# One load queue, reordered mixing evictions, and a last weight unit in column halves, in an eight-core hybrid encoder layer

**Profile.** One profiled execution on the slowest core, in us unless ns is written; L12 is line 12 of the kernel. 1 busy time (PEld: TensorE's weight loads), 2 busy tenths in 40 slices (PEclk: granted clock), 3 DMA queues, 4 the chain that ended last, 5 costly groups with the idle time before them and its releaser, 6 DMA issues.

```text
span 715.6 us, 7886 instructions; the slowest of 8 cores (709.2 to 715.6 us)
## 1 busy us (share of the span) xinstructions
PE 702.1 (98%) x2963; PEld 517.6 (72%) x2963; DVE 395.8 (55%) x606; ACT 245.7 (34%) x313; POOL 235.0 (33%) x103
## 2 busy tenths in 40 slices
PE   7999999999999999999999899999999999999996
PEld 4788888888888888888887666777767555565664
DVE  4396546455464552111122936779643677887894
ACT  4442222222222212222122244524322445655583
POOL 0446444445444453434335335334432000000000
PEclk8999999999999999999999999999999999999998
DMA  8523223222332323333332364552766299999992
GB/s 247 175 88 119 89 88 118 87 90 89 88 114 83 92 82 84 104 94 93 94 95 89 102 206 156 183 167 98 236 191 249 74 330 333 333 327 344 320 335 88
DMA packets 32901, 113.98 MB, mean 159 GB/s; under 512 B 4320, under 2 KB 4928, under 8 KB 32864
## 3 DMA queue, kind: packets, MB, share of 16 engines
q1 hardware_dynamic: 30752, 109.81, 47.5%
q10 hardware_dynamic: 2112, 3.67, 1.7%
HBM read 112.38 MB, written 1.18 MB: 159 GB/s over the span
## 4 chain that ended last, share of the span: by engine, by line
PE 94%; DVE 3%; DMA 1%; issue 1%; ACT 1%; DVEq 0%; SPq 0%; ACTq 0%
PE bank L632 91%; DMA raw<-f1i 1%; PE bank L698 1%; PE bank L876 0%; DVE hO L1233 0%; DVE xf L1216 0%; PE bank L845 0%; ACT wH L958 0%; PE bank L837 0%; DVE xf L1215 0%; DVE wL L1132 0%; DVE sqsum L1145 0%; DVE vtmp L1329 0%; DVE gv L1392 0%; DVE osum L1226 0%
## 5 line engine op out<-in xcount | busy, mean ns | idle before, releaser
L626 POOL TENSOR_TENSOR wL<-raw,wH 128x1024 fp32r<-128x1024 f32 (+1 forms) x97 | 232.4, 2402 | 304.2 <-ACT wH L958 304.0
L958 ACT ACTIVATE wH<-raw 128x1024 fp32r<-128x1024 f32 (+1 forms) x167 | 172.1, 1044 | 216.3 <-PE bank L632 133.2
L632 PE MATMUL bank<-hH,wH 128*128 128x512 f32 (+2 forms) x472 | 189.8, 405 | 2.7 <-ACT hH L986 2.6
L632 PE MATMUL bank<-hL,wH 128*128 128x512 f32 (+2 forms) x472 | 184.2, 394 | 0.0
L632 PE MATMUL bank<-hH,wL 128*128 128x512 f32 (+1 forms) x464 | 182.2, 396 | 0.0
L632 PEld LDWEIGHTS bank<-hH,wH 128*128 128x128 f32 (+1 forms) x472 | 90.0, 191 | 27.2 <-ACT hH L986 3.7
L632 PEld LDWEIGHTS bank<-hL,wH 128*128 128x128 f32 (+1 forms) x472 | 89.5, 190 | 22.4 <-issue 1.5
L632 PEld LDWEIGHTS bank<-hH,wL 128*128 128x128 f32 x464 | 88.6, 191 | 20.8
L1132 DVE TENSOR_TENSOR wL<-raw,wH 128x1024 fp32r<-128x1024 f32 x70 | 83.6, 1223 | 24.0 <-ACT wH L958 22.9
L632 PE MATMUL bank<-wH,hO 128*96 128x512 f32 x204 | 72.3, 437 | 0.2 <-DVE wL L1132 0.2
L632 PE MATMUL bank<-hidH,wH 128*128 128x512 f32 x176 | 69.8, 396 | 0.0
(11 more groups left out here) (239 smaller groups left out, 667.0 us busy)
## 6 DMA issues: line engine op xcount, KB each, us to landing
raw<-mix SPq DMA_DIRECT2D x74, 512.0 KB, 5.5
raw<-f SPq DMA_DIRECT2D x66, 512.0 KB, 16.2
raw<-f1i SPq DMA_DIRECT2D x44, 512.0 KB, 3.6
raw<-f1o SPq DMA_DIRECT2D x16, 448.0 KB, 3.3
raw<-f1o SPq DMA_DIRECT2D x8, 512.0 KB, 3.5
xT<-x ACTq DMA_DIRECT2D x2, 512.0 KB, 8.2
xT<-x SPq DMA_DIRECT2D x2, 512.0 KB, 12.9
tab<-table ACTq DMA_DIRECT2D x1, 674.5 KB, 7.1
```

The lines of the kernel that those rows point to most:

```text
L626: pool.tensor_tensor(low[:, 0:n], raw[RAW_SLOT[u][0]][:, 0:n], high[:, 0:n].bitcast(F32), ALU.subtract).then_inc(s_low_pool, 1)
L632: return pe.matmul(out, lhsT, rhs, start=start, stop=stop, skip_group_check=True)
L958: act.activation(wH[s][:, 0:n], raw[RAW_SLOT[u][0]][:, 0:n], ACT.Copy).then_inc(s_wH, 1)
```

**Old kernel.**

| what | value |
|---|---|
| median of 3 runs | 715.6 us (715.29 to 716.31) |
| profiled execution, its own time | 717.47 us |
| span of its slowest core (core 6) | 715.6 us; the others 709.2 to 712.7 us |
| mean granted clock, core 6 / the others | 0.976 / 0.982 to 0.995 |
| PE, DVE, ACT, POOL busy | 98%, 55%, 34%, 33% |
| chain that ended last | PE 94%, DVE 3%, DMA 1%, issue 1%, ACT 1% |
| first weight part (ACT `wH`) starts | 10.32 us, after waiting 7.37 us for DMA |
| last PE matmul ends | 708.97 us |
| DMA share, 5 to 20 us | 0.97, 1.00, 1.01 in three windows of 5 us |

**Reference program.**

```python
def half_swiglu(x, norm_g, w_in, w_out):
    h = rmsnorm(x, norm_g)
    gate, up = jnp.split(h @ w_in, 2, axis=-1)
    return x + 0.5 * ((jax.nn.silu(gate) * up) @ w_out)
...
def token_mixing(x, norm_g, w_in, w_gate_up, b_gate, gla_norm_g, sinks,
                 w_br_gla, w_br_swa, w_out, state_gla=None, cache_k=None, cache_v=None):
    h = rmsnorm(x, norm_g)
    gq, gk, gv, gr, glr, sq, sk, sv, gate_gla, gate_swa = in_projection(h, w_in)
    q, k, v, la = gla_features(gq, gk, gv, glr, w_gate_up, b_gate)
    ...                                    # GLA recurrence -> o_gla, s_gla
    ...                                    # sliding-window attention -> o_swa, caches
    merged = jax.nn.sigmoid(gate_gla) * (o_gla @ w_br_gla) + jax.nn.sigmoid(gate_swa) * (o_swa @ w_br_swa)
    return x + merged @ w_out, s_gla, k_keep, v_keep

x = half_swiglu(x, *ffn1); x = token_mixing(x, *mix); x = half_swiglu(x, *ffn2); y = rmsnorm(x, norm_final)
```

**Modification.** The opening loads all go through one queue in a new order, and unit 0 is loaded, split into `wH` and `wL`, and used in two halves. `first_blocks` is reordered by pairs of feature tiles, with 6 warming steps where there were 7. After `F1O` the squares are summed over partitions (`norm(1)`) behind `GLR` and not behind `SK`; ScalarE copies `xf`; VectorE evicts `GLR`, `SK`, `SV` and `XI 0` before it makes `hO` (the new step `HO`); and the first own queries `SQ0.*` come behind `GK1` in the list. The last weight unit is multiplied in two halves of its columns, the first into the block's bank and the second into `norm_bank`. The final norm sums the squares in three pieces, the gain row is multiplied ahead of the scale, and the two halves of the output are scaled and stored by two engines. The declarations of the new semaphores and three new columns of `small` (`xsum`, `xsq_last`, `mean_first`) are left out below.

```diff
--- before.py
+++ after.py
@@ -91,9 +91,9 @@
     def u(*names_and_steps):
         o.extend(("u", n) if isinstance(n, str) else n for n in names_and_steps)
 
-    u("GLR0", "SK0", ("RS", 0), "SV0", ("XI", 0))
-    u("GK0", ("XI", 1), ("VK", 0), ("LG", 0), "SQ0.0", ("SP", 0), "SQ0.1", "SQ0.2")
-    u("GK1", "SQ0.3", ("LA", 0), ("LG", 1), ("DE", 0), ("SP", 1), "SQ1.0", ("QT", 0), "SQ1.1", ("KD", 0))
+    u("GLR0", ("RS", 0), "SK0", "SV0", ("XI", 0), ("HO", 0))
+    u("GK0", ("XI", 1), ("VK", 0), ("LG", 0))
+    u("GK1", ("SP", 0), "SQ0.0", "SQ0.1", "SQ0.2", "SQ0.3", ("LA", 0), ("LG", 1), ("DE", 0), ("SP", 1), "SQ1.0", ("QT", 0), "SQ1.1", ("KD", 0))
     u("GK2", "SQ1.2", "SQ1.3", ("LA", 1), ("LG", 2), ("DE", 1), ("SP", 2), ("PT", 0), "GQ0.0", ("QT", 1), ("KD", 1))
     u("GK3", ("LA", 2), ("LG", 3), "GQ0.1", ("DE", 2), ("SP", 3), ("PT", 1), ("SC", 0), "GQ0.2", ("SC", 1), ("EX", 0),
       "GQ0.3", ("KD", 2))
@@ -122,7 +122,7 @@
 MIX_UNITS = [n for kind, n in MIX_ORDER if kind == "u"]
 FULL = ("GLR", "GK", "GV")
 WINDOWED = ("SK", "SV")
-NO_BLOCK = ("RS", "VO", "OH", "GM", "SP", "LA", "DE", "KD", "EX", "GP", "GE", "GX", "OQ", "GN", "TH", "NM", "GO")
+NO_BLOCK = ("RS", "HO", "VO", "OH", "GM", "SP", "LA", "DE", "KD", "EX", "GP", "GE", "GX", "OQ", "GN", "TH", "NM", "GO")
 TWO_BLOCKS = ("VT", "OX")
 
 
@@ -232,7 +232,7 @@
 RAW, RAW_GROWN = 4, (4, 3, 2, 2)
 WPARTS, WPARTS_LATE = 4, 2
 AHEAD, AHEAD_LATE, AHEAD_DVE = 3, 5, 3
-FIRST, WARM = 5, 7
+FIRST, WARM = 5, 6
 
 
 def slots(grow, none=()):
...
@@ -594,17 +601,21 @@
                     sp.wait_ge(*emptied(*FREED_BY[grown], 2 if FREED_BY[grown][0] in TWO_BLOCKS else 1))
                 sp.dma_start(raw[s][:, 0:n], src).then_inc(s_raw[s], 16)
 
+            def load_x(i):
+                sp.dma_start(xT[:, 2 * i:2 * i + 2, :], x_in[:, 2 * i:2 * i + 2, :]).then_inc(s_x[i], 16)
+
             sp.dma_start(vec[:, :], vectors).then_inc(s_vec, 16)
-            load(0)
+            sp.dma_start(raw[0][:, 0:UC // 2], w_f1i[0][:, 0:UC // 2]).then_inc(s_half_raw, 16)
+            load_x(0)
+            sp.dma_start(raw[0][:, UC // 2:UC], w_f1i[0][:, UC // 2:UC]).then_inc(s_raw[0], 16)
             load(1)
-            for i in range(2, KD // 2):
-                sp.dma_start(xT[:, 2 * i:2 * i + 2, :], x_in[:, 2 * i:2 * i + 2, :]).then_inc(s_x[i], 16)
+            for i in range(1, KD // 2):
+                load_x(i)
             for u in range(2, N_UNITS):
                 load(u)
 
-            for q in range(NB):
-                sp.wait_ge(s_y, q + 1)
-                sp.dma_start(o_y[:, q * BC:(q + 1) * BC], xt[:, q * BC:(q + 1) * BC]).then_inc(s_out, 16)
+            sp.wait_ge(s_y_last, 1)
+            sp.dma_start(o_y[:, BC:D], fin_row[:, BC:D]).then_inc(s_out, 16)
             sp.wait_ge(s_out, 16 * (7 + NB))
 
         @block.gpsimd
@@ -680,6 +691,21 @@
                     m = mm(out[0:NO, :], xHL[:, k, 0], low[:, cols], start=False, stop=(last and i == KT_UNIT - 1))
                 m.then_inc(s_unit, 1)
 
+            def last_part(b, u, xHL, k0, ready):
+
+
+                high, low = parts(u)
+                pe.wait_ge(*parted(u))
+                pe.wait_ge(*ready)
+                for half, (out, signal) in enumerate(((banks[BANK[b]], s_cols), (norm_bank, s_unit))):
+                    to = slice(0, HB)
+                    for i in range(KT_UNIT):
+                        cols = slice(i * BC + half * HB, i * BC + (half + 1) * HB)
+                        mm(out[0:NO, to], xHL[:, k0 + i, 0], high[:, cols], start=(half == 1 and i == 0), stop=False)
+                        mm(out[0:NO, to], xHL[:, k0 + i, 1], high[:, cols], start=False, stop=False)
+                        m = mm(out[0:NO, to], xHL[:, k0 + i, 0], low[:, cols], start=False, stop=(i == KT_UNIT - 1))
+                    m.then_inc(signal, 1)
+
             def native_part(b, u, last, x, k0, ready):
 
                 out = banks[BANK[b]]
@@ -711,36 +737,53 @@
                 for i in range(WARM):
                     mm(norm_bank[:, :], fs[:, 0:P], fs[:, :])
 
-                def low_of_x(k):
+                def high(u, k):
+                    pe.wait_ge(s_high, k + 1)
+                    if k < KD // 2 and u == 0:
+                        pe.wait_ge(s_half_high, 1)
+                    else:
+                        pe.wait_ge(s_wH, SPLIT_RANK[u])
+                    mm(banks[u][:, :], parts(u)[0][:, k * P:(k + 1) * P], hH[:, k], start=(k == 0), stop=False)
+
+                def low_of_x(u, k):
                     pe.wait_ge(s_h, k + 1)
-                    for u in range(2):
-                        m = mm(banks[u][:, :], parts(u)[0][:, k * P:(k + 1) * P], hL[:, k], start=False,
-                               stop=(k == KD - 1))
-                        if k == KD - 1:
-                            m.then_inc(s_unit, 1)
+                    m = mm(banks[u][:, :], parts(u)[0][:, k * P:(k + 1) * P], hL[:, k], start=False,
+                           stop=(u == 0 and k == KD - 1))
+                    if u == 0 and k == KD - 1:
+                        m.then_inc(s_unit, 1)
 
                 def low_of_w(u, k):
-                    if k == 0:
+                    if k < KD // 2 and u == 0:
+                        pe.wait_ge(s_half_low, 1)
+                    else:
                         pe.wait_ge(*parted(u))
-                    mm(banks[u][:, :], parts(u)[1][:, k * P:(k + 1) * P], hH[:, k], start=False, stop=False)
-
-                for k in range(KD):
-                    pe.wait_ge(s_high, k + 1)
-                    for u in range(2):
-                        if k == 0:
-                            pe.wait_ge(s_wH, SPLIT_RANK[u])
-                        mm(banks[u][:, :], parts(u)[0][:, k * P:(k + 1) * P], hH[:, k], start=(k == 0), stop=False)
-                    if k >= 1:
-                        low_of_w(0, k - 1)
-                    if k >= 2:
+                    m = mm(banks[u][:, :], parts(u)[1][:, k * P:(k + 1) * P], hH[:, k], start=False,
+                           stop=(u == 1 and k == KD - 1))
+                    if u == 1 and k == KD - 1:
+                        m.then_inc(s_unit, 1)
+
+                for k in range(2):
+                    high(0, k)
+                for k in range(2):
+                    low_of_w(0, k)
+                for k in range(2):
+                    low_of_x(0, k)
+                for k in range(2):
+                    high(1, k)
+                for k in range(2):
+                    low_of_x(1, k)
+                for pair in range(2, KD, 2):
+                    for k in range(pair, pair + 2):
+                        for u in range(2):
+                            high(u, k)
+                    for k in range(pair, pair + 2):
+                        low_of_w(0, k)
                         low_of_w(1, k - 2)
-                    if k >= 3:
-                        low_of_x(k - 3)
-                low_of_w(0, KD - 1)
-                for k in (KD - 2, KD - 1):
+                    for k in range(pair, pair + 2):
+                        for u in range(2):
+                            low_of_x(u, k)
+                for k in range(KD - 2, KD):
                     low_of_w(1, k)
-                for k in range(KD - 3, KD):
-                    low_of_x(k)
 
             for kind, name, units, b in STEPS:
                 if kind == "F1I":
@@ -766,12 +809,11 @@
                         mm(out[0:rows, :], gate, hH[:, k], start=(k == 0), stop=False)
                         m = mm(out[0:rows, :], gate, hL[:, k], start=False, stop=(k == KD - 1))
                     m.then_inc(s_unit, 1)
+                    norm(1)
                 elif kind in FULL:
                     full_block(b, units, hH, hL)
                 elif kind in WINDOWED:
                     window_block(b, units[0])
-                    if kind == "SK":
-                        norm(1)
                 elif kind in PARTED:
                     part, last = name[1], name[1] == PARTS[kind] - 1
 
@@ -790,6 +832,8 @@
                         if kind not in ("BS", "F2I"):
                             k0 = part // 2 * KT_UNIT
                         native_part(b, units[0], last, x32, k0, ready)
+                    elif units[0] == N_UNITS - 1:
+                        last_part(b, units[0], x, k0, ready)
                     else:
                         own_part(b, units[0], part, last, x, k0, ready)
                 elif kind == "XI":
@@ -976,16 +1020,17 @@
                 link(act.activation(rstd[:, :], norm_bank[:, :], ACT.Ln, scale=1.0 / D, bias=eps))
                 act.activation(rstd[:, :], rstd[:, :], ACT.Exp, scale=-0.5).then_inc(s_rstd, 1)
 
-            for i in range(2):
-                act.dma_start(xT[:, 2 * i:2 * i + 2, :], x_in[:, 2 * i:2 * i + 2, :]).then_inc(s_x[i], 16)
             act.preload_act_table_set("natural_log_exp_and_others")
-            split(0)
+            act.wait_ge(s_half_raw, 16)
```

(102 more changed lines are left out.)

**Forecast.** The prediction took TensorE, busy 98% of the span, as the bound, so only its waits and lower clock could pay. Opening 4.0, mixing start 2.5 and end 1.4 sum to 7.9 us, taken as 7.4: 708.2 us, range 704.8 to 711.8.

**Effect.** About level: a run takes 0.31% less time than it did.

The changed kernel takes 713.16 us (median), the kernel before 715.78 us in the same series: a ratio of 0.9969, 95% interval 0.9961 to 0.9978, or 1.6 to 2.8 us less. The median is that of 20 executions, of which four ran in a slower state of the chip (748 to 796 us), and the ratio leaves those out. The forecast was 708.2 us with a range of 704.8 to 711.8 us, and the time lies above that range. The later runs came from chips of different speed (the kernel before took 716.3, 724.4 and 726.2 us on them), so they are compared by their ratio to the kernel before on the same chip, and by stretches of their traces.

What follows compares the result with a forecast made beforehand.

Steps and rivals of the forecast that it cites:

- 2.5 us saved: Start of mixing: 2.1 us of waits and 1.0 us of the clock, 3.1 us, less 0.6 for what shows up later.
- The evictions now come before the own features, and a full GK block covers the features: Start of mixing: the reason given for saving TensorE's waits for gate (1.11 us) and value eviction (1.01 us).
- 1.0 us of the clock: Start of mixing: counted saving from the 0.66 clock that lasted 5 us behind the waits, worth 1.7 us.
- 0.5 us for it: Whole kernel: 7.9 us taken as 7.4, since the slowest core also depends on clock dips elsewhere.
- Opening: 4.0 us: First two blocks: real matmuls from about 8.5 us, blocks ending near 21.3 us, not 25.26; 4.0 us saved.
- End: 1.4 us: Last eviction to last scaling's end: 3.8 us falls to about 2.4 us, 1.4 us saved.
- The other side, with about 718 us: Mixing: TensorE waits later for the decay chain, clock falls, costing more than saved; about 718 us; chance of slower 0.03.

Runs made afterwards that it cites:

- the first three experiments: Changed kernel with old unit order and late features; with old mixing list and old unit order; with key cache loaded first: ratios to before 1.0006, 0.9980, 0.9960.

**Why the prediction was right in direction and wrong at the start of the mixing part.**

The forecast was 7.4 us less (708.2 us); measured were 2.6 us less (713.16 against 715.78 us, ratio 0.9969, interval 0.9961 to 0.9978).

**The main cause: the waits taken away at the start of the mixing part came back there, in two new forms, and fell on the slowest cores.** From the last eviction of the first feed-forward part to the first eviction of a GLA value block the kernel before took 64.3 to 66.0 us on its eight cores. The changed one took 65.1 to 66.3 us on five and 69.4 to 70.3 us on three, and these three were its slowest. The forecast had counted 2.5 us saved; the median of the cores rose by 0.65 us (65.2 to 65.85 us), so 3.15 of the 4.8 us that are missing lie here. With the key copies moved behind the gate logits and the light weight units evenly spread between the heavy ones, the same kernel took 63.3 us there (median) and at most 64.3 us: 2.6 us under the changed kernel's median, 6 us under its worst core, and near the 62.7 us that the forecast amounts to. Its time was 0.9939 of that of the kernel before (0.9916 to 0.9962), where the changed kernel had 0.9969 on one chip and 0.9989 on another. So the two causes are shown, but with both undone the kernel still gains 4.4 us and not 7.4 us; 1.1 us of the rest are the opening, and the others stay open.

**"The evictions now come before the own features, and a full GK block covers the features": the step that failed.**

- The gate eviction's wait of 1.11 us did go. The value eviction's of 1.01 us stayed, at 0.8 to 1.9 us. Its work stood behind a wait of 3.19 us (2.7 to 5.0 us by core) for the key cache, which in the kernel before had landed by then, and behind two small copies that took 2.46 and 2.35 us in place of 0.25 and 0.17 us, since GpSimd was splitting three units at that time (392.70 to 399.81 us). VectorE sat idle for the first, and the copies were slow beside GpSimd's splits: the third, with GpSimd done, took 0.26 us. I moved durations of rows to another place and did not ask what runs beside them there. With the copies late the wait was gone.
- A new wait of 1.5 to 2.9 us came up for the low part of the third GK unit. The moved query units make a run of six light ones ahead of it. Some of them are multiplied whole and hold their raw buffer until TensorE is done; the one load queue waits for such a buffer at its head, and the load of that third key unit stands behind. From its issue to the end of its split are 8.4 us. With the light units evenly spread the third key unit was not waited for, and 1.0 to 2.1 us came up at a later unit instead, whose split ScalarE holds back behind work that waits for VectorE. So neither cause alone is the whole: undone singly they gave 0.7 us (order) and 0.9 us (copies) in the median stretch, together 2.6 us.
- The rest of the change with the units in the old order, so that the features are made late and nothing covers them, was worse still: a wait of 3.7 us for the features, 69.6 us for the stretch, and no gain over the kernel before (ratio 1.0006).

**"1.0 us of the clock": counted for all cores and true for some.** The forecast took the waits away and with them a fall of the clock behind them. I read that fall from the slowest core, where the granted clock was 0.66 for 5 us behind the waits. Four of the eight cores of the kernel before show 64.3 to 64.6 us for the stretch and kept a clock of 1.00 there, so they had no clock to gain; the other four (0.66 to 0.77 in the same 5 us) show 65.8 to 66.0 us. In the changed kernel the clock fell on three cores, and worse: on core 5 TensorE was busy for 2.11 of 5 us, and then had a clock of 0.66 with 15 matmuls in 5 us. On core 6, with waits of 2.6 us in all, the stretch took 65.4 us; on core 5, with 4.7 us of waits and the lower clock behind them, 70.3 us. The time is that of the slowest of eight cores, so it is the second number that is paid, and I had left 0.5 us for it. With both causes undone the clock stayed at 1.00 on all eight cores. It did not fall behind every such pause: one core with 3.7 us of waits kept 1.00 and took 66.3 us, and the runs do not show why. The median core gained 4.7 us (712.0 to 707.3 us); the slowest core of the profiled execution, which came out 3.4 us above the median time, 1.3 us.

**"Opening: 4.0 us": right in mechanism, too large.** 2.9 us (median over cores of the first gate eviction, 34.35 to 31.45 us). The 4.0 us were read from core 6, whose clock was 0.64 from 15 to 20 us. On the three cores where it had been 0.55 to 0.64 the opening gained 4.0 to 5.1 us, on the others 3.2 us or less. The first real matmuls start at 8.2 to 10.3 us, where I had forecast about 8.5 us. Behind them the loads are the limit: the second pair of token tiles is split from 12.5 to 13.4 us on, TensorE waits up to 1.8 us for it and 0.3 to 1.7 us for the second weight unit, and the last pair's split ends at 17.3 to 18.3 us, where I had counted 15.5 to 16 us. The clock stayed at 1.00 on seven cores; on core 5 it was 0.66 from 15 to 20 us.

**"End: 1.4 us" (half of the last block evicted, squared and scaled behind the last matmul): right.** From the last matmul's end to the last scaling's end are 3.80 us before (708.97 to 712.77) and 2.45 us after (708.80 to 711.25).

**The other side, with about 718 us, named half of it.** The forecast's strongest rival said that TensorE would wait later for the decay chain (first logits and softplus, now behind the features) and the clock would fall again, which would cost more than is saved. TensorE did wait later and the clock did fall, and this cost the greater part of what is missing, though not more than was saved. The waits were for values and weights, and not for the decay chain.

**What to carry to other kernels.**

When work moves to an earlier place, ask for each step of it what it waits for there (a cache load that had always landed) and what runs beside it there (GpSimd); its duration in the old place holds only for the old place. With few buffers and one queue in order, a unit that is freed only by the matrix engine blocks every load behind it, so spread such units evenly and follow the queue, not only the order of the multiplications. And for a time that is the slowest of eight cores, read a stretch on all cores: waits of 2.6 us on a good core had become 4.7 us and a lower clock on the core that counted.

**What the runs showed of the hardware.**

- A VectorE copy of 64x192 float32 took 2.46 us while GpSimd ran a split, and 0.26 us without it. Products of two SBUF tensors were slowed too: with the copies late, the two for the features together took 3.65 us and the gain product 3.02 us on core 4, against 0.96 us for either in the kernel before. Evictions out of PSUM in the same time (0.36 and 0.18 us for the values) were not. Core 4 with the copies late:

```profile
392.73 7.75 POOL L637 TENSOR_TENSOR wL<-raw,wH 128x1024 fp32r<-128x1024 f32 x3 [3.73 <-ACT wH L1002]
393.37 0.36 DVE L1376 TENSOR_TENSOR vw<-bank,rstd 128x192 f32<-128x192 f32 x1 [1.42 <-PE bank L643]
...
394.58 3.65 DVE L1236 TENSOR_TENSOR osum<-xT,rstd 128x512 f32<-128x512 f32 x2
398.27 3.02 DVE L1504 TENSOR_TENSOR osum<-osum,vec 128x768 f32<-128x768 f32 x1
```

The Trainium skill, "GPSIMD Engine Reference", section "Key points", says that GpSimd shares its SBUF interfaces with VectorE, in contention with VectorE instructions in a 2-port mode or with two SBUF inputs. The traces agree for the products (two SBUF inputs, slowed) and for the evictions (one, not slowed). No row names the mode of the copies; their rate fits, as 160 more elements cost 0.09 us there (0.17 to 0.26 us) and 0.18 us in the evictions.
- On the chip of the first three experiments the granted clock was 0.81 on cores 0 to 3 through the second feed-forward part, where all cores of the first chip had 1.00 with the changed kernel (windows of core 0 with the old order of units):

```profile
600.00:640.00 40.00, 40.00 (x139) 0.81 1.00 330
640.00:680.00 40.00, 40.00 (x137) 0.81 1.00 330
```

The Trainium skill, "TensorE: Matmul & The Clock Gate", section "Seeing it yourself", tells of a limiter for a whole die that grants 13/16 of the clock, which is 0.8125, under dense matmuls on three or more of its cores. The 0.81 agrees with that figure. The condition does not: from 100 to 560 us TensorE was 98% busy or more on all eight cores of both chips at a mean clock of 0.99 to 1.00. Why some chips showed the 0.81 and others did not, these runs don't tell. From the last GLA output eviction to the last F2I eviction those four cores took about 7 us more than the cores of the first chip, and the kernel before took 724.4 us there against 715.8 us. This is why only ratios are compared here.
